# Expert weights issued ahead of the choice of tokens, with three of their high parts made there

## The chip, the cores and the metric

One core of a Trainium2 chip runs the whole kernel. The metric is device time in microseconds (us) of one execution. Engines are named TensorE (PE in the profile, its weight loads PEld), VectorE (DVE), ScalarE (ACT), GpSimd (POOL) and SyncE (SP); a q behind a name is that engine's sequencer, which issues transfers and handles semaphores.

## The reference, cut to what matters

One encoder layer over 1024 sample tokens and 256 prompt tokens, all in float32: projections, gated linear attention, grouped-query attention, and then a mixture of 16 experts in which each expert chooses its tokens. The last part is where the change lies:

```
def _expert_choice_ffn(h, w_router, w_e_gate, w_e_up, w_e_down):
    ...
    aff = jax.nn.softmax((ht @ w_router).astype(jnp.float32), axis=-1)
    gate_vals, idx = lax.top_k(aff.T, cap)
    xe = ht[idx]
    hid = jax.nn.silu(jnp.einsum('ecd,edf->ecf', xe, w_e_gate)) * jnp.einsum('ecd,edf->ecf', xe, w_e_up)
    ye = jnp.einsum('ecf,efd->ecd', hid, w_e_down) * gate_vals[..., None].astype(h.dtype)
    out = jnp.zeros((T, D), ye.dtype).at[idx.reshape(-1)].add(ye.reshape(-1, D))
    ...
```

It is done for each of the two request groups. Each expert takes cap = 128 of the sample tokens and 32 of the prompt tokens; model width is 1024, expert width 2048. The expert weights are 16 x 3 x 8 MB.

## The kernel before, in words

The layer runs as stages one after another, each in a block that all engines enter and leave together. Three of them matter.

`finish_mixer` ends with the transposed affinities `affT` (16 experts x 1280 tokens) in SBUF and the normalised tokens `h2` in memory.

`choose` (L1340) finds the chosen tokens of all experts at once. SP raises the stage's five counters (`ph.start`, L83), waits until VectorE has filled the buffer `vals`, and moves `affT` into it in three pieces, SBUF to SBUF (L1366). VectorE waits for the three landings and then runs 16 rounds of max, max_index and match_replace (L1379, L1381, L1383), each waiting for the one before. After that it builds the lists, TensorE turns them in four transposes (L1416), and VectorE writes the slots: token numbers `slots_i`, gate values `slots_g` (up to L1409). ScalarE and GpSimd do nothing in this stage. The stage ends when all engines arrive, and GpSimd clears its semaphores.

`experts` (L1421) loops over 16 experts. The weights of one expert come in 24 pieces of 1 MB (`UNITS`), in six phases of four: phases 0 and 2 are halves of w_e_gate, 1 and 3 of w_e_up, 4 and 5 of w_e_down. They go round a ring of eight buffers `raw` (`NRAW`), so phases 0 and 1 of expert 0 fill it. The order on each engine is written out by hand:

- SP raises 14 counters, then issues the pieces (L1477). Ahead of a phase it waits for the prompt products of two phases ago (`p_full`, L1471), and ahead of a piece for the split of the piece that held the buffer before (`w_lo`, L1473-1474). For expert 0 these waits are met in phases 0 and 1.
- POOL copies the rows of expert 0 (L1483), waits for the row counter, and gathers 128 and 32 tokens of `h2` by two indirect transfers (L1487). Later it does the same one expert ahead, and adds results to `y` by indirect transfers (L1504).
- A float32 product with the sample tokens is made of three products of rounded parts. ScalarE makes the high part `whl[0]` of a piece (`high`, L1518) up to `LEAD` = 3 pieces ahead, VectorE the low part `whl[1]` (`low`, L1567). Ahead of the loop ScalarE makes high parts 0, 1 and 2, taking turns with the high parts of the turned tokens `xS` (L1557); VectorE does likewise with the low parts (L1614, L1567, L1572).
- TensorE waits for both gathers, turns the tokens in three groups (L1628, L1632), and then, in each phase, makes the prompt products straight from `raw` (L1665, 64 matmuls) and the sample products piece by piece (L1654, 12 matmuls each).

Transfers issued by SP go through one hardware queue (q1 in the profile), those of POOL through a software queue (q0). The only time-critical lines of the set-up that a sentence doesn't give are the stage order in `program`:

```
            choose(nc, affT, cst, slots_i, slots_g, slots_q)
        experts(nc, h2, dram["y"], dram["w_e_gate"], dram["w_e_up"], dram["w_e_down"], slots_i, slots_g, slots_q, cst)
```

Of the kernel before, what the change touches and what calls it, by code (L numbers as in the profile page):

```python
# [8 lines left out]
ACT = mybir.ActivationFunctionType  # L9
# [7 lines left out]
P = 128  # L17
# [12 lines left out]
NE, FF = 16, 2048  # L30
# [1306 lines left out]
        ph.clear()  # L1337


def choose(nc, affT, cst, slots_i, slots_g, slots_q):  # L1340

    with ExitStack() as ctx:
        ph = Phase(nc, ctx, "tk")
        HW, ROWS = TS // 2, 3 * 32
        vals = ph.sb("aff", [ROWS, HW])
        lists = ph.sb("lists", [ROWS, 4, CS])
        idx, offset = ph.sb("idx", [ROWS, CS], U32), ph.sb("offset", [ROWS, 1])  # L1350
        a_first, diff = ph.sb("a_first", [CS, NE]), ph.sb("diff", [CS, NE])
        b_sb = ph.sb("b", [CS, 2, NE])
        quarter = ph.sb("quarter", [P, 1])
        ps = ph.ps("ps", [P, 4, 512])
        moved_in = ph.landed("moved_in")
        step, filled, conv, turned, out = ph.done("step", "filled", "conv", "tp", "out")
        parts = [(0, HW), (HW, TS), (TS, T)]

        with nc.Block() as block:

            @block.sync
            def _(sp):
                ph.start(sp)
                sp.wait_ge(filled, CR + 1)
                for i, (a, b) in enumerate(parts):
                    sp.dma_start(vals[32 * i:32 * i + NE, 0:b - a], affT[:, a:b]).then_inc(moved_in, 16)  # L1366

            @block.vector
            def _(dve):
                dve.memset(vals[:], -1.0).then_inc(filled, 1)  # L1370
                for i, (a, _b) in enumerate(parts):
                    dve.memset(offset[32 * i:32 * i + 32], float(a)).then_inc(filled, 1)
                for j in range(4):
                    dve.memset(quarter[CP * j:CP * j + CP], float(j)).then_inc(filled, 1)
                dve.wait_ge(moved_in, 16 * len(parts))
                for r in range(CS // 8):
                    k, v8 = CR + 3 * r, lists[:, 0, r * 8:r * 8 + 8]
                    dve.wait_ge(step, k)
                    dve.max(v8, vals[:]).then_inc(step, 1)  # L1379
                    dve.wait_ge(step, k + 1)  # L1380
                    dve.max_index(idx[:, r * 8:r * 8 + 8], v8, vals[:]).then_inc(step, 1)  # L1381
                    dve.wait_ge(step, k + 2)
                    dve.match_replace(vals[:], v8, vals[:], -1.0).then_inc(step, 1)  # L1383

                dve.wait_ge(step, CR + 3 * (CS // 8))
                dve.tensor_copy(lists[:, 1], idx[:]).then_inc(conv, 1)
                dve.wait_ge(conv, CR + 1)
                dve.wait_ge(filled, CR + 8)
                dve.tensor_scalar(lists[:, 1], lists[:, 1], offset[:], None, ALU.add).then_inc(conv, 1)
                dve.wait_ge(conv, CR + 2)  # L1390
                dve.tensor_copy(lists[:, 2:4], lists[:, 0:2, ::-1]).then_inc(conv, 1)
                dve.wait_ge(conv, CR + 3)
                for j in range(1, 4):
                    dve.tensor_copy(lists[64:96, 0:2, CP * j:CP * j + CP], lists[64:96, 0:2, 0:CP]).then_inc(conv, 1)
                dve.wait_ge(turned, CR + 4)
                (a_val, a_row), (b_val, b_row) = ([ps[0:CS, j + q, c:c + NE] for q in range(2)] for j, c in ((0, 0), (2, 32)))
                for q, src in enumerate((b_val, b_row)):
                    dve.tensor_copy(b_sb[:, q], src).then_inc(out, 1)
                dve.tensor_copy(slots_g[1][:], ps[:, 0, 64:64 + NE]).then_inc(out, 1)
                dve.tensor_copy(slots_i[1][:], ps[0:CP, 1, 64:64 + NE]).then_inc(out, 1)  # L1400
                dve.tensor_scalar(slots_q[:], ps[:, 1, 64:64 + NE], 4.0, quarter[:], ALU.mult, ALU.add).then_inc(out, 1)
                dve.wait_ge(out, CR + 5)
                dve.tensor_tensor(a_first[:], a_val, b_sb[:, 0], ALU.is_ge).then_inc(out, 1)
                dve.tensor_tensor(slots_g[0][:], a_val, b_sb[:, 0], ALU.max).then_inc(out, 1)
                dve.tensor_tensor(diff[:], a_row, b_sb[:, 1], ALU.subtract).then_inc(out, 1)
                dve.wait_ge(out, CR + 8)
                dve.tensor_tensor(diff[:], diff[:], a_first[:], ALU.mult).then_inc(out, 1)
                dve.wait_ge(out, CR + 9)
                dve.tensor_tensor(slots_i[0][:], diff[:], b_sb[:, 1], ALU.add).then_inc(out, 1)  # L1409
                dve.wait_ge(out, CR + 10)  # L1410

            @block.tensor
            def _(pe):
                pe.wait_ge(conv, CR + 6)
                for j in range(4):
                    pe.transpose(ps[0:CS, j, 0:ROWS], lists[:, j], cst["ident"][0:ROWS, 0:ROWS]).then_inc(turned, 1)  # L1416

        ph.clear()


def experts(nc, h2, y, w_gate, w_up, w_down, slots_i, slots_g, slots_q, cst):  # L1421


    with ExitStack() as ctx:
        ph = Phase(nc, ctx, "ex")
        HF, QW = FF // 2, FF // 8
        UNITS, PHASES, PU = 24, 6, 4
# [12 lines left out]
        gate = [ph.sb(f"gate{j}", [P, 1]) for j in range(2)]  # L1440
        rows_x = [ph.sb(f"rows_x{j}", [n, 1], U32) for j, n in enumerate((CS, CP))]
        rows_y = [ph.sb(f"rows_y{j}", [P, 1], U32) for j in range(2)]
        ps_s, ps_p, ps_t = ph.ps("ps_s", [P, 2, HF]), ph.ps("ps_p", [P, 2, 512]), ph.ps("ps_t", [P, 2, 512])
        w_in, x_in = ph.landed("w_in", NRAW), ph.landed("x_in", 2)
        w_hi, w_lo, u_done, p_full = ph.done("w_hid", "w_lod", "u_done", "p_full")
        act_s, act_p, dve_s, dve_p = ph.done("act_s", "act_p", "dve_s", "dve_p")
# [3 lines left out]
        y_q = y.rearrange("t (c d) -> (t c) d", c=4)  # L1450
        gu_d = [w.rearrange("e (k p) c -> p e k c", p=P) for w in (w_gate, w_up)]
        dn_d = w_down.rearrange("e (k p) c -> p e k c", p=P)

        def experts_of(eng, body):

# [4 lines left out]
        with nc.Block() as block:  # L1460

            @block.sync
            def _(sp):
                ph.start(sp)
                with sp.Fori(0, NE) as e:
                    one = bass.ds(e, 1)
                    for f in range(PHASES):
                        sp.wait_ge(p_full, CR + PHASES * e + f - 1)
                        ph.settle(sp)
                        for i in range(PU):  # L1470
                            j, k = PU * f + i, slice(2 * i, 2 * i + 2)  # L1471
                            sp.wait_ge(w_lo, CR + UNITS * e + j - NRAW + 1)
                            if f < 4:  # L1473
                                src = gu_d[f % 2][:, one, k, f // 2 * HF:(f // 2 + 1) * HF]
                            else:
                                src = dn_d[:, one, (f - 4) * FC + 2 * i:(f - 4) * FC + 2 * i + 2]
                            sp.dma_start(raw[:, j % NRAW], src.rearrange("p e k c -> p (e k) c")).then_inc(w_in[j % NRAW], 16)  # L1477

            @block.gpsimd
            def _(pool):  # L1480
# [32 lines left out]
            def _(act):  # L1513
                def high(e, j):
                    e, j = (e, j) if j < UNITS else (e + 1, j - UNITS)
                    act.wait_ge(w_in[j % NRAW], 16 * (UNITS // NRAW * e + j // NRAW) + 16)
                    act.wait_ge(u_done, CR + UNITS * e + j - NHL + 1)
                    act.activation(whl[0][:, j % NHL], raw[:, j % NRAW], ACT.Copy).then_inc(w_hi, 1)  # L1518
# [32 lines left out]
                                act.activation(yS[:], ps_s[:, 0], ACT.Copy, scale=gate[0][:]).then_inc(act_s, 1)  # L1551

                for r in range(2):
                    if r < LEAD:
                        high(0, r)
                    act.wait_ge(turned, CR + r + 2)
                    act.activation(xS[:, 0, 4 * r:4 * r + 4], ps_t[:, 1 - r].rearrange("p (k t) -> p k t", t=CS), ACT.Copy).then_inc(turn_hi, 1)  # L1557
                for r in range(2, LEAD):
                    high(0, r)
                experts_of(act, body)  # L1560

            @block.vector
# [155 lines left out]
def program(nc, dram):  # L1718

    with ExitStack() as ctx:  # L1720
# [11 lines left out]
        with nc.Block() as block:  # L1732

            @block.sync
            def _(sp):
                sp.dma_start(ident[:], dram["ident"]).then_inc(consts_in, 16)
                sp.wait_ge(consts_in, 16)
# [24 lines left out]
        with ExitStack() as router:  # L1762
            affT = router.enter_context(nc.sbuf_tensor("affT", [NE, T], F32))
            finish_mixer(nc, dram["x"], merged, dram["w_out"], dram["norm_ffn"], dram["w_router"], cst, dram["y"], h2, affT)
            choose(nc, affT, cst, slots_i, slots_g, slots_q)
        experts(nc, h2, dram["y"], dram["w_e_gate"], dram["w_e_up"], dram["w_e_down"], slots_i, slots_g, slots_q, cst)

# [45 lines left out]
```

## Time and profile before

| | |
|---|---|
| median of 3 runs | 3546.83 us (3546.57 to 3550.61) |
| the profiled execution: its own time | 3547.88 us |
| the profiled execution: span from first to last instruction | 3546.3 us |
| mean granted TensorE clock | 0.924 |
| busy share of PE, PEld, DVE, ACT, POOL | 90%, 69%, 49%, 42%, 16% |
| bytes moved | 590 MB, of them 490 MB on SP's queue |
| `choose` begins, its slots are written | about 1991.6 us, 2036.5 us |
| first product of the experts | 2058.07 us |

Times in views are us from the span's start. A row of the timeline is: start, duration, engine, line, operation, output <- inputs, shapes, count, and in brackets how long the engine was idle before it and what released it.

### The profile page before, as it was taken

How to read it: one execution, taken by the hardware profiler on the slowest of the kernel's cores; microseconds unless marked ns; L12 is line 12 of the kernel's file. 1: busy time of each engine (PE TensorE's matmuls, PEld its weight loads, DVE VectorE, ACT ScalarE, POOL GpSimd, SP SyncE). 2: the span in 40 equal slices, each digit the busy share in tenths (PEclk: the TensorE clock that was granted, in tenths of full speed). 3: DMA queues.
4: the chain of work that ended last, by engine and by line, in shares of the span. 5: the costliest groups of instructions: out<-in, count | busy, mean ns of one | idle time of the engine just before them, and what ended most of it. 6: DMA issues, size and time to landing. Idle time of an engine off the chain costs nothing. (4 is left out here: it accounts for less than half of the span.)

```text
span 3546.3 us, 52427 instructions
## 1 busy us (share of the span) xinstructions
PE 3189.3 (90%) x19762; PEld 2456.3 (69%) x19762; DVE 1721.5 (49%) x1734; ACT 1498.4 (42%) x1577; POOL 582.4 (16%) x738
## 2 busy tenths in 40 slices
PE   5999999996997957777969389999999999999998
PEld 4888888874996834444857267777777777777776
DVE  3001010004997135454222566766676667666765
ACT  3111111103665124433124155665566556655654
POOL 0026666300000012222000011111111111110010
PEclk7999999998999966666989699999999999999999
DMA  4233333211001311111444088888888887888884
GB/s 149 73 108 126 104 120 106 88 45 48 18 18 45 113 63 45 45 45 45 145 155 136 37 329 281 288 297 285 281 284 298 287 280 281 286 285 282 287 281 169
DMA packets 186072, 590.22 MB, mean 166 GB/s; under 512 B 14160, under 2 KB 34272, under 8 KB 186000
## 3 DMA queue, kind: packets, MB, share of 16 engines
q1 hardware_dynamic: 152656, 490.20, 38.4%
q0 software_dynamic: 21904, 75.97, 7.3%
q10 hardware_dynamic: 11440, 23.07, 1.9%
q8 instruction: 47, 0.77, 0.1%
q14 instruction: 25, 0.20, 0.0%
HBM read 517.02 MB, written 72.09 MB: 166 GB/s over the span
## 5 line engine op out<-in xcount | busy, mean ns | idle before, releaser
L1567 DVE TENSOR_TENSOR ex_w_lo<-ex_w_raw,ex_w_hi 128x2048 fp32r<-128x2048 f32 x384 | 879.9, 2292 | 450.4 <-ACT ex_w_hi L1518 450.3
L1518 ACT ACTIVATE ex_w_hi<-ex_w_raw 128x2048 fp32r<-128x2048 f32 x384 | 735.5, 1916 | 522.3 <-PE ex_ps_s L1654 467.3
L1654 PE MATMUL ex_ps_s<-ex_w_hi,ex_xS 128*128 128x512 f32 x2048 | 578.2, 395 | 0.2 <-DVE ex_xS L1572 0.2
L1654 PEld LDWEIGHTS ex_ps_s<-ex_w_hi,ex_xS 128*128 128x128 f32 x2048 | 375.9, 188 | 99.7 <-issue 25.9
L358 DVE TENSOR_TENSOR pj_w_lo<-pj_w_raw,pj_w_hi 128x4096 fp32r<-128x4096 f32 x13 | 59.1, 4546 | 567.0 <-ACT pj_w_hi L294 567.0
L1654 PE MATMUL ex_ps_s<-ex_w_lo,ex_xS 128*128 128x512 f32 x1024 | 316.4, 390 | 0.0
L1654 PE MATMUL ex_ps_s<-ex_w_hi,ex_hidS 128*128 128x512 f32 x1024 | 307.9, 403 | 0.0
L119 PE MATMUL pj_ps_chan<-act_hl,pj_w_hi 128*128 128x512 f32 (+1 forms) x1152 | 256.2, 357 | 0.0
L1665 PE MATMUL ex_ps_p<-ex_w_raw,ex_xP 128*32 128x256 f32 x4096 | 235.1, 381 | 0.0
L1504 POOL DMA_INDIRECT y<-ex_ye_s,ex_rows_y x16 | 43.7, 2728 | 1145.6 <-DVE ex_ye_s L1610 1145.6
L108 PE MATMUL pj_ps_tok<-pj_w_hi,act_hl 128*128 128x512 f32 x560 | 219.1, 391 | 2.7 <-DVE act_hl L353 2.7
L1654 PEld LDWEIGHTS ex_ps_s<-ex_w_lo,ex_xS 128*128 128x128 f32 x1024 | 192.2, 188 | 41.4
L110 PE MATMUL pj_ps_tok<-pj_w_hi,act_hl 128*128 128x512 f32 x560 | 218.8, 391 | 0.0
L109 PE MATMUL pj_ps_tok<-pj_w_lo,act_hl 128*128 128x512 f32 x560 | 218.8, 391 | 0.0
L1654 PEld LDWEIGHTS ex_ps_s<-ex_w_hi,ex_hidS 128*128 128x128 f32 x1024 | 182.8, 188 | 46.7 <-issue 13.2
L119 PEld LDWEIGHTS pj_ps_chan<-act_hl,pj_w_hi 128*128 128x128 f32 x1152 | 191.3, 188 | 34.1
L1665 PEld LDWEIGHTS ex_ps_p<-ex_w_raw,ex_xP 128*32 128x32 f32 x4096 | 126.7, 110 | 100.1 <-issue 23.4
L299 ACT ACTIVATE pj_stage<-pj_ps_tok 128x512 f32<-128x512 f32 x70 | 41.9, 599 | 308.5 <-PE pj_ps_tok L110 308.5
L1103 PE MATMUL gl_ps<-gl_v,gl_k_hat_turned 64*128 64x256 f32 x288 | 128.5, 708 | 38.4 <-DVE gl_states L1040 22.6
L1654 PE MATMUL ex_ps_s<-ex_w_lo,ex_hidS 128*128 128x512 f32 x512 | 159.5, 393 | 0.0
L299 ACT ACTIVATE pj_stage<-pj_ps_chan 128x512 f32<-128x512 f32 (+1 forms) x72 | 35.3, 525 | 287.3 <-PE pj_ps_chan L119 243.6
L119 PE MATMUL pj_ps_chan<-act_hl,pj_w_lo 128*128 128x512 f32 (+1 forms) x576 | 143.4, 357 | 0.0
(254 smaller groups left out, 5013.8 us busy)
## 6 DMA issues: line engine op xcount, KB each, us to landing
ex_w_raw<-w_e_gate SPq DMA_DIRECT2D x128, 1024.0 KB, 11.4
ex_w_raw<-w_e_up SPq DMA_DIRECT2D x128, 1024.0 KB, 12.3
ex_w_raw<-w_e_down SPq DMA_DIRECT2D x128, 1024.0 KB, 8.5
pj_w_raw<-w_cols ACTq DMA_DIRECT2D x11, 2048.0 KB, 8.8
proj_t<-pj_stage SPq DMA_DIRECT2D x70, 256.0 KB, 2.0
proj_c<-pj_stage SPq DMA_DIRECT2D x48, 256.0 KB, 2.1
pj_gamma<-proj_t POOLq DMA_DIRECT2D x20, 320.0 KB, 3.3
proj_t<-pj_gamma POOLq DMA_DIRECT2D x20, 320.0 KB, 2.5
```

What stands on the lines that cost most here:

```text
L108: pe.matmul(out, a[0], b[0], start=first, stop=False)
L109: pe.matmul(out, a[0], b[1], start=False, stop=False)
L110: return pe.matmul(out, a[1], b[0], start=False, stop=last)
L119: mm = pe.matmul(banks[:, c, 0:b - a], w(part, k), act(other, k, a, b), start=(k == 0 and part == other), stop=(k == KC - 1 and part == 1))
L299: act.activation(stage[:, s, 0:width], src, ACT.Copy).then_inc(p_out, 1)
L358: dve.tensor_tensor(wlo[:, s], raw[:, s], whi[:, s].bitcast(F32), ALU.subtract).then_inc(w_lo, 1)
L1103: pe.matmul(u_ps[n % 2], khT[rows, c // 2], v[rows, c // 2], start=True, stop=True).then_inc(u_full, 1)
L1504: pool.indirect_dma_start(dst, bass.IndirectOffsetOnAxis(ap=rows_y[j][:, 0:1], axis=0), src[:], None, compute_op=ALU.add).then_inc(scatter ...
L1518: act.activation(whl[0][:, j % NHL], raw[:, j % NRAW], ACT.Copy).then_inc(w_hi, 1)
L1567: dve.tensor_tensor(whl[1][:, j % NHL], raw[:, j % NRAW], whl[0][:, j % NHL].bitcast(F32), ALU.subtract).then_inc(w_lo, 1)
L1654: mm = pe.matmul(ps_s[:, s, c:c + 512], x(part, k), whl[w][:, j % NHL, kk, c:c + 512], start=k == 0 and part + w == 0, stop=k == 2 * PU - ...
L1665: mm = pe.matmul(ps_p[CP * c:CP * c + CP, f % 2, 0:QW], x(k, c), raw[:, j % NRAW, k % 2, QW * c:QW * c + QW], start=k == 0, stop=k == 2 * ...
```

## The change

The allocation of the experts' tiles and semaphores now comes first, and `choose` is called from inside `experts`, between these and the PSUM tiles. In the block of `choose`, SP raises the choice's counters, then the experts' 14, then issues the eight pieces of phases 0 and 1 of expert 0, and only then waits for the filled buffer and issues the three moves of `affT`. ScalarE, which had nothing to do in that block, makes the high parts of pieces 0, 1 and 2 there as they land. In the experts' block SP begins with phase 2 of expert 0 (written out) and loops over experts 1 to 15; ScalarE's prologue keeps the two high parts of the tokens alone.

```
-def choose(nc, affT, cst, slots_i, slots_g, slots_q):
+def choose(nc, affT, cst, slots_i, slots_g, slots_q, start_weights, first_high):
...
             def _(sp):
                 ph.start(sp)
+                start_weights(sp)
                 sp.wait_ge(filled, CR + 1)
                 for i, (a, b) in enumerate(parts):
                     sp.dma_start(vals[32 * i:32 * i + NE, 0:b - a], affT[:, a:b]).then_inc(moved_in, 16)
...
+            @block.scalar
+            def _(act):
+                first_high(act)
+
...
-def experts(nc, h2, y, w_gate, w_up, w_down, slots_i, slots_g, slots_q, cst):
+def experts(nc, affT, h2, y, w_gate, w_up, w_down, slots_i, slots_g, slots_q, cst):
...
-        ps_s, ps_p, ps_t = ph.ps("ps_s", [P, 2, HF]), ph.ps("ps_p", [P, 2, 512]), ph.ps("ps_t", [P, 2, 512])
...
+        def start_weights(sp):
+            ph.start(sp)
+            for j in range(NRAW):
+                f, k = j // PU, slice(2 * (j % PU), 2 * (j % PU) + 2)
+                sp.dma_start(raw[:, j], gu_d[f][:, 0:1, k, 0:HF].rearrange("p e k c -> p (e k) c")).then_inc(w_in[j], 16)
+
+        def first_high(act):
+            for j in range(LEAD):
+                act.wait_ge(w_in[j], 16)
+                act.activation(whl[0][:, j], raw[:, j], ACT.Copy).then_inc(w_hi, 1)
+
+        choose(nc, affT, cst, slots_i, slots_g, slots_q, start_weights, first_high)
+        ps_s, ps_p, ps_t = ph.ps("ps_s", [P, 2, HF]), ph.ps("ps_p", [P, 2, 512]), ph.ps("ps_t", [P, 2, 512])
...
             def _(sp):
-                ph.start(sp)
-                with sp.Fori(0, NE) as e:
+                def phases(e, which):
                     one = bass.ds(e, 1)
-                    for f in range(PHASES):
+                    for f in which:
...
+                phases(0, range(NRAW // PU, PHASES))
+                with sp.Fori(1, NE) as e:
+                    phases(e, range(PHASES))
...
                 for r in range(2):
-                    if r < LEAD:
-                        high(0, r)
                     act.wait_ge(turned, CR + r + 2)
                     act.activation(xS[:, 0, 4 * r:4 * r + 4], ps_t[:, 1 - r].rearrange("p (k t) -> p k t", t=CS), ACT.Copy).then_inc(turn_hi, 1)
-                for r in range(2, LEAD):
-                    high(0, r)
                 experts_of(act, body)
...
-            choose(nc, affT, cst, slots_i, slots_g, slots_q)
-        experts(nc, h2, dram["y"], dram["w_e_gate"], dram["w_e_up"], dram["w_e_down"], slots_i, slots_g, slots_q, cst)
+            experts(nc, affT, h2, dram["y"], dram["w_e_gate"], dram["w_e_up"], dram["w_e_down"], slots_i, slots_g, slots_q, cst)
```

## Rows read from the trace of the kernel before

**Rows 1.** The chain that ended last, in order of time (start us, us, what).

```profile
2040.38 9.99 DMA ex_xe<-h,ex_rows_x
...
2058.07 11.16 PE ex_ps_s L1654 x48
2069.23 3.59 PE ex_ps_p L1665 x64
2072.82 11.10 PE ex_ps_s L1654 x48
```

**Rows 2.** The timeline at the start of the choice of tokens.

```profile
1992.28 2.41 SPq L1366 DMA_DIRECT2D tk_aff<-affT  x3
...
1995.95 0.69 DVE L1379 MAX8 tk_lists<-tk_aff 96x8 f32<-96x512 f32 x1 [3.01 <-DMA tk_aff<-affT]
```

**Rows 3.** The timeline from the end of the choice to expert 0.

```profile
2036.35 0.17 DVE L1409 TENSOR_TENSOR slots_i<-tk_diff,tk_b 128x16 uint32<-128x16 f32 x1
...
2038.75 2.64 SPq L1477 DMA_DIRECT2D ex_w_raw<-w_e_gate  x4
2039.02 1.05 POOL L1487 DMA_INDIRECT ex_xe<-h,ex_rows_x  x1 [1.22 <-SPq L83]
...
2041.71 8.18 SPq L1477 DMA_DIRECT2D ex_w_raw<-w_e_up  x4
2045.66 1.91 ACT L1518 ACTIVATE ex_w_hi<-ex_w_raw 128x2048 fp32r<-128x2048 f32 x1 [54.85 <-DMA ex_w_raw<-w_e_gate]
...
2050.50 1.03 PE L1628 MATMUL ex_ps_t<-identity,ex_xe 32*128 32x32 f32 x8 [15.47 <-DMA ex_xe<-h,ex_rows_x]
...
2053.36 4.48 PE L1665 MATMUL ex_ps_p<-ex_w_raw,ex_xP 128*32 128x256 f32 x64
...
2055.04 2.29 DVE L1567 TENSOR_TENSOR ex_w_lo<-ex_w_raw,ex_w_hi 128x2048 fp32r<-128x2048 f32 x1 [0.25 <-ACT ex_w_hi L1518]
...
2055.19 3.00 POOL L1487 DMA_INDIRECT ex_xe<-h,ex_rows_x  x1 [0.83 <-POOL ex_rows_x L1483]
```

**Rows 4.** Source L83, SP, 1991 to 1992.2 us: the choice's counters.

```profile
L83 SPq EVENT_SEMAPHORE  x5: 17/17/17, 1991.6 to 1991.8; - x5
```

**Rows 5.** Bursts of four weights, tile view (ns min/median/max, first, last start), and 2125-2131 us.

```profile
L1477 SPq DMA_DIRECT2D ex_w_raw<-w_e_gate x4: 373/373/797, 2210.9 to 2212.8; - x4
...
DMA to landing us min/median/max: 6.8/9.6/12.5
...
DMA to landing us min/median/max: 5.2/8.1/12.6
...
2125.00:2131.00 6.00, 6.00 (x38) 4.56 (x40) 5.34 (x5) 4.39 (x5) 0.00 (x0) 1.00 1.03 418
```

The first landing line is that of the four loads above it, the second that of four loads of w_e_down issued from 2087.8 us; the last row ends with the granted clock, the DMA share and GB/s.

**Rows 6.** Linear attention: loads on SP's queue, tile views, 1325 to 1330.5 us.

```profile
L867 SPq DMA_DIRECT2D gl_qk<-proj_c x2: 346/348/350, 1328.4 to 1328.9; - x2
...
DMA to landing us min/median/max: 4.6/5.1/5.6
...
L872 SPq DMA_DIRECT2D gl_bias<-b_gk_f x1: 447/447/447, 1330.0 to 1330.0; - x1
...
DMA to landing us min/median/max: 4.3/4.3/4.3
```

**Rows 7.** POOL's transfers: all gathers, direct loads, and the last two scatters.

```profile
DMA to landing us min/median/max: 8.7/9.8/11.2
...
at_q_in<-proj_t POOLq DMA_DIRECT2D x10, 512.0 KB, 3.9
...
3533.76 1.59 POOL L1504 DMA_INDIRECT y<-ex_ye_s,ex_rows_y  x1 [72.45 <-DVE ex_ye_s L1610]
3535.65 1.55 POOL L1504 DMA_INDIRECT y<-ex_ye_p,ex_rows_y  x1 [0.30 <-issue]
...
y<-ex_ye_p,ex_rows_y POOLq DMA_INDIRECT x1, 4.9
```

The first line is that of tile ex_xe over the whole span (32 gathers); the last that of the transfers from 3530 us on.

**Rows 8.** Busy times from 2054 to 2056 us; granted clock third from the end.

```profile
2054.00:2056.00 2.00, 2.00 (x35) 0.94 (x28) 1.75 (x3) 2.00 (x3) 1.17 (x3) 0.73 1.01 403
```

## The prediction

> **What bounds it now.** I read the chain of waits first. From 2058 us to the end it is one engine: the products of expert 0's first quarter start at 2058.07 us, take 11.16 us as all later ones do (11.10), and TensorE never waits again [rows 1]. So in the last 1488 us no transfer and no other engine sets the time; whatever this change does is the movement of one instant, the start of the first expert product. The piece ahead of it in that chain is a transfer, the gather of expert 0's tokens, 9.99 us long [rows 1].
>
> Next I read the timeline, first at the start of the choice. SP issues the three moves of affT into VectorE's buffer from 1992.28 to 1994.69, and the first maximum starts at 1995.95, released by their landing [rows 2]. From there to 2036.5 VectorE works through one dependent chain (48 steps of search, then the selection), so the choice is as late as the moves are. ScalarE is idle all that time: the first weight copy of the experts ends a wait of 54.85 us [rows 3].
>
> Then the same view around the start of the experts. The slots are written at 2036.35; POOL copies expert 0's rows and issues the two gathers at 2039.02 and 2040.38; SP begins 8 MB of weights at 2038.75; the gathers land just before TensorE's first transpose at 2050.50; turning the tokens, splitting weights and the prompt products fill the 7.57 us to 2058.07 [rows 1, 3]. What is to be seen is that weights and gather share the wires, and that the gather is waited for, not the weights: the first weight was copied at 2045.66, with TensorE still idle.
>
> **Part by part.** *SP.* Before its wait and its moves, SP now raises the experts' 14 counters and issues eight 1 MB loads. The five increments of the choice run from 1991.6 to 1991.8, 0.05 to 0.06 us each [rows 4]; 19 of them and the first issue put the first weight at about 1992.8, when nothing else is on the queue.
>
> The load itself: a burst of four such loads on an idle queue, issued from 2210.9 to 2212.8, had its first landing 6.8 us after its issue and its last 12.5 us after its own [rows 5]. So the four took 14.4 us, that is 6.8 and then 2.53 per MB; while full, the queue moved 418 GB/s [rows 5]. Eight MB on an idle queue: 6.8 + 7 x 2.53 = 24.5 us. The loads of w_e_down begin quicker (first landing 5.2) [rows 5], which gives 5.2 + 17.7 = 22.9 as the lower end; for the upper I allow 1 us, which is 0.4 MB of stray transfers at that rate: 25.5. For HBM loads the Trainium skill (DMA: Bandwidth & Descriptors, Where 436 GB/s comes from) holds that the memory's share of about 358 GB/s per core binds, not the ports; the trace disagrees, with its 418 over 6 us. By that figure 8.39 MB would last 23.4 us instead of some 20, an estimate, and the sum below would be 3 us larger.
>
> The three moves stand behind this on the same queue. What that costs is seen in the linear-attention stage: a 0.5 KB load, issued at 1330.0 behind two of 640 KB, landed after 4.3 us, with the larger one issued 1.1 us before it (1328.9, 5.6 us) to 0.3 us [rows 6]; the moves themselves, with nothing ahead of them, are in 1.3 us after the last was issued [rows 2]. The small load did not overtake. So the moves land with the last weight, plus or minus 0.8; I take plus 0.4. SP's own stall adds nothing on top: the eight issues took 2038.75 to 2049.89, 11.1 us, because the later ones were held back [rows 3], and the moves' 2.41 us after that end some 14 us after the start, before the eighth MB is in. That gives 1992.8 + 24.5 + 0.4 = 2017.7 in place of 1995.9: **the choice starts 21.8 us later** (from 1992.7 + 22.9 - 0.8, 18.9 later, to 1992.9 + 25.5 + 0.8, 23.3 later). Queued behind the moves are all of VectorE's chain, then TensorE's four transposes, the slots, the rows and the gather; nothing of them overlaps with the wait.
>
> *ScalarE.* Three copies of 1.9 us [rows 3] run as weights land, from 2000 to about 2007, in the idle stretch. Their cost is nothing; without that cover it would be 5.7 us.
>
> *Start of the experts.* The eight issues and 14 increments go from here. POOL's gather waited 1.22 us, the increments being the last releaser; the second expert's gather, with no SP to wait for, also stood 0.83 us behind its row copies [rows 3], so 0.4 us is won.
>
> The gather now has the wires alone: the weights landed 19 us before the slots exist, and the next loads wait for the first prompt products. In the kernel before both are in 11.3 us after the first issue (2039.02 to 2050.36). All 32 gathers share the wires with weights, median 9.8 [rows 7], so the price alone is not shown. From below: direct 512 KB loads by POOL, 3.9 us from issue [rows 7]; the second gather starts 1.36 later, so no less than 4.5 us for both. From above: the last two scatters, alone on the wires, the second issued 1.89 us after the first and landing 4.9 us later, 6.8 in all [rows 7]; each adds to what is there and issues in about 1.6 us where the gather took 1.05. I take 5.6, the scatters less that issue time: they are the nearest form. **Gain 5.7 us** (4.5 to 6.8).
>
> *From gather to first product.* VectorE waited 0.25 us for ScalarE's second weight copy before it could split that weight and the second half of the tokens [rows 3]. With three copies done it does not. But the prompt products run from 2053.36 to 2057.84 whatever it does, so I take 0.1 us (0 to 0.25).
>
> *Clock.* TensorE's granted clock averages 0.73 over 2054 to 2056 [rows 8]: it rose from its lower level to the full one near 2055.1, 4.6 us after TensorE went to work. It will again stand idle first and start cold. If the rise came later, the first prompt products would lengthen from 4.48 us to at most twice the 3.59 of the next ones [rows 1], 7.2 us; an earlier rise wins nothing, as VectorE's order ends when they do now. I take 0, with +2.7 as the end.
>
> *Nothing:* the peeled loop of SP keeps waits and order from phase 2 of expert 0 on; later allocation of the PSUM tiles moves no instruction.
>
> **Sum.** +21.8 - 0.4 - 5.7 - 0.1 = **+15.6 us**. The profiled execution took 3547.88 (span 3546.3 and 1.6 around it), 1.05 above the median 3546.83; on the median the sum gives **3562**. The ends are 18.9 - 7.5 = +11 and 23.3 - 4.9 + 2.7 = +21, so 3558 to 3568.
>
> **Rivals.** *The moves are not held by the weights* (not slower). Each engine would have to serve the small packets past what it holds. Then the moves cost only SP's own issue time: 11.1 us if it is held back as now, 5 us if the eight go at the 0.62 us of an unhindered one. Less the 6.2 us won, that is +4.9 down to -1.2: 3546 to 3552, inside 0.2% either way. The landings of [rows 6] speak against it. It decides below a delay of 13.3 us. The Trainium skill (DMA: Bandwidth & Descriptors, Queues, rings and completion order) says that completion is not in order per issuing engine, as data descriptors carry no barrier; by that rule this rival could happen; the trace shows no more of it than those 0.3 us. Chance 0.08.
>
> *The gather is no faster alone.* Then its 9.8 us are its own latency (scattered rows) and only 0.5 us is won: +21.3, 3568. For it: 32 gathers within 8.7 to 11.2 [rows 7]. Against: the lone scatter's 6.8 us for two. Chance 0.12.
>
> *The early load hides fully.* This would be so if the choice did not wait for its moves, or they were issued first; the code has them after, and the first maximum is released by them [rows 2]. It would give 3546.8 - 6.2 = 3541, within 0.2%. Chance 0.02.
>
> **How the numbers follow.** A measurement of this kernel can tell about 0.2%, 7.1 us, from no change. My forecast, slower by 11 to 21 us, has 0.76; the slow gather 0.12; the two cases without delay 0.10, nearly all inside 0.2%; 0.02 is left for a larger gain. So faster 0.02, same 0.09, slower 0.89. The range takes the forecast's bounds and the slow gather: 3557 to 3569.
>
> **What would show it.** In the changed profile: weights issued near 1993; the moves landing, and the first maximum starting, near 2017.7; the search unchanged at 48 steps and some 37 us; slots near 2058; the gather landing about 5.6 us after its first issue; the first product near 2074; each later quarter still 11.1 us. A first maximum before 2009 would make the forecast wrong, as would a gather under 4 us or over 9, or a TensorE that waits again after its first product.

## The result, and the profile after

The changed kernel took 3563.82 us, median of 6 runs (3561.55 to 3565.14), beside 3548.49 for the kernel before; the ratio is 1.0043, with a 95% interval of 1.0032 to 1.0055. So it is slower by 15.3 us on the medians, and by 16.0 us from span to span of the two profiled executions (3562.3 and 3546.3). The forecast was 3562, slower. (SP's waits ahead of a phase and a piece, placed above at L1471 to L1474, stand at L1468 and L1472.)

The timeline of the changed kernel from the choice to the first expert products:

```profile
1990.14 0.27 ACT L1233 ACTIVATE affT<-fm_ps_a 16x128 f32<-16x128 f32 x1 [0.94 <-PE fm_ps_a L1311]
...
1992.30 2.21 SPq L1462 DMA_DIRECT2D ex_w_raw<-w_e_gate  x4
1994.55 6.33 SPq L1462 DMA_DIRECT2D ex_w_raw<-w_e_up  x4
1999.23 1.91 ACT L1467 ACTIVATE ex_w_hi<-ex_w_raw 128x2048 fp32r<-128x2048 f32 x1 [8.82 <-DMA ex_w_raw<-w_e_gate]
2000.92 4.02 SPq L1367 DMA_DIRECT2D tk_aff<-affT  x3
...
2017.83 0.69 DVE L1380 MAX8 tk_lists<-tk_aff 96x8 f32<-96x512 f32 x1 [25.29 <-DMA tk_aff<-affT]
...
2058.24 0.18 DVE L1410 TENSOR_TENSOR slots_i<-tk_diff,tk_b 128x16 uint32<-128x16 f32 x1
...
2060.76 1.05 POOL L1508 DMA_INDIRECT ex_xe<-h,ex_rows_x  x1 [0.92 <-POOL ex_rows_x L1504]
...
2065.89 1.03 PE L1645 MATMUL ex_ps_t<-identity,ex_xe 32*128 32x32 f32 x8 [8.97 <-DMA ex_xe<-h,ex_rows_x]
...
2068.75 5.13 PE L1682 MATMUL ex_ps_p<-ex_w_raw,ex_xP 128*32 128x256 f32 x64
...
2073.81 0.73 PE L1671 MATMUL ex_ps_s<-ex_w_hi,ex_xS 128*128 128x512 f32 x2
```

The two executions do not reach the choice at the same instant. The last copy of `affT` is the common mark; in the timeline of the kernel before it is this row:

```profile
1990.54 0.27 ACT L1233 ACTIVATE affT<-fm_ps_a 16x128 f32<-16x128 f32 x1 [0.94 <-PE fm_ps_a L1311]
```

From that mark the first maximum went from 5.41 us [rows 2] to 27.69. This is the row to look at: VectorE stands idle for 25.29 us until the moves of `affT` are in. SP issued them only when it had the eight weights out, from 2000.92, and they then waited for the megabytes ahead of them. The tile view of the moves has their issue and their way:

```profile
L1367 SPq DMA_DIRECT2D tk_aff<-affT x3: 588/1044/2306, 2000.9 to 2004.4; - x3
...
DMA to landing us min/median/max: 13.5/13.8/15.7
```

The eighth load, issued at 1998.57, landed 18.7 us later, at 2017.3; the moves came in from 2016.6 to 2017.8, beside it. The search itself is as long as it was: slots at 40.40 us after the first maximum before [rows 2, 3], 40.41 after.

The chain of waits after, from the gather on (start, duration, what):

```profile
2062.11 3.64 DMA ex_xe<-h,ex_rows_x
...
2068.82 5.07 PE ex_ps_p L1682 x64
2073.88 11.10 PE ex_ps_s L1671 x48
2084.99 3.59 PE ex_ps_p L1682 x64
2088.58 11.10 PE ex_ps_s L1671 x48
```

The gather's piece of 9.99 us [rows 1] is now 3.64, and from the first product on the rows repeat those of before: TensorE alone, 11.10 and 3.59. Nothing is won or lost from 2073.8 to the last product.

### The profile page after: what moved, and what is told of

It reads as the page before. It is cut to its first block and busy times, and to the rows that moved or that the text cites. A ratio compares the mean times of both kernels' runs of the same rounds, so it can differ in the third digit from the quotient of the medians.

```text
span 3562.3 us, 52353 instructions
## 1 busy us (share of the span) xinstructions
PE 3191.4 (90%) x19762; PEld 2458.7 (69%) x19762; DVE 1721.5 (48%) x1734; ACT 1498.9 (42%) x1577; POOL 582.0 (16%) x738
```

## The experiments

The theory: the moves are held by what stands ahead in SP's queue, and what is won is the gather, which has the wires to itself. Rivals: that traffic as such delays the choice, in any order; that early weights and high parts are themselves worth time. The stages of every kernel, in us from the last copy of `affT`, worked out from the rows of their timelines:

| kernel | first maximum | slots written | gather issued | first transpose | first product |
|---|---|---|---|---|---|
| before | 5.4 | 46.0 | 48.5 | 60.0 | 67.5 |
| after: 8 MB ahead of the moves | 27.7 | 68.3 | 70.6 | 75.8 | 83.7 |
| moves first, then 8 MB | 4.9 | 45.5 | 47.6 | 52.9 | 61.3 |
| 8 MB first, moves on ScalarE's queue | 10.2 | 50.8 | 52.9 | 58.2 | 66.2 |
| 4 MB, moves, 4 MB | 18.1 | 58.7 | 60.8 | 66.0 | 73.7 |
| moves, 4 MB; 4 MB in the experts' block | 4.9 | 45.5 | 47.6 | 59.4 | 67.7 |
| moves first, 8 MB, no early high parts | 4.9 | 45.5 | 47.6 | 52.8 | 60.8 |
| moves first, again | 4.9 | 45.5 | 47.6 | 52.7 | 60.2 |

**Moves first.** The edit, against the changed kernel:

```
                 ph.start(sp)
-                start_weights(sp)
                 sp.wait_ge(filled, CR + 1)
                 for i, (a, b) in enumerate(parts):
                     sp.dma_start(vals[32 * i:32 * i + NE, 0:b - a], affT[:, a:b]).then_inc(moved_in, 16)
+                start_weights(sp)
```

> The moves are issued first, the experts' counters and the 8 MB behind them. Theory (the moves are held in SP's queue, and the gain is the gather with empty wires): first maximum near 1996, slots near 2036.4, gather in 5.0 us from its first issue, first product near 2052; 6 us less than before (ratio 0.998). Rival (traffic as such slows the choice, in whatever order it is issued): first maximum or the 48 steps late by 5 us or more, and no gain.

Its timeline:

```profile
1990.08 0.27 ACT L1233 ACTIVATE affT<-fm_ps_a 16x128 f32<-16x128 f32 x1 [0.94 <-PE fm_ps_a L1311]
...
1991.82 1.88 SPq L1366 DMA_DIRECT2D tk_aff<-affT  x3
...
1994.58 2.46 SPq L1462 DMA_DIRECT2D ex_w_raw<-w_e_gate  x4
1994.97 0.69 DVE L1380 MAX8 tk_lists<-tk_aff 96x8 f32<-96x512 f32 x1 [2.48 <-DMA tk_aff<-affT]
...
1997.08 6.28 SPq L1462 DMA_DIRECT2D ex_w_raw<-w_e_up  x4
...
2035.38 0.17 DVE L1410 TENSOR_TENSOR slots_i<-tk_diff,tk_b 128x16 uint32<-128x16 f32 x1
...
2037.69 1.05 POOL L1508 DMA_INDIRECT ex_xe<-h,ex_rows_x  x1 [0.92 <-POOL ex_rows_x L1504]
...
2042.96 1.03 PE L1645 MATMUL ex_ps_t<-identity,ex_xe 32*128 32x32 f32 x8 [8.90 <-DMA ex_xe<-h,ex_rows_x]
...
2045.81 5.63 PE L1682 MATMUL ex_ps_p<-ex_w_raw,ex_xP 128*32 128x256 f32 x64
...
2051.38 0.72 PE L1671 MATMUL ex_ps_s<-ex_w_hi,ex_xS 128*128 128x512 f32 x2
```

3543.67 us against 3547.63, ratio 0.9984 (0.9975 to 0.9993). The same 8 MB in the same stage, only behind the moves, and the whole delay is gone: the first maximum comes 4.9 us after the mark, and the search under that traffic takes the 40.41 us it takes without (1994.97 to 2035.38). The rival that traffic as such slows the choice falls. The gather is in 5.1 us after its first issue (the transposes start at 5.27), and the first product comes 6.2 us sooner than before; on the medians the gain is 4.0 us.

**Moves on another queue.** SP issues its weights first, as in the changed kernel; ScalarE issues the moves:

```
                 start_weights(sp)
-                sp.wait_ge(filled, CR + 1)
-                for i, (a, b) in enumerate(parts):
-                    sp.dma_start(vals[32 * i:32 * i + NE, 0:b - a], affT[:, a:b]).then_inc(moved_in, 16)
...
             def _(act):
+                act.wait_ge(filled, CR + 1)
+                for i, (a, b) in enumerate(parts):
+                    act.dma_start(vals[32 * i:32 * i + NE, 0:b - a], affT[:, a:b]).then_inc(moved_in, 16)
                 first_high(act)
```

> Weights first on SP as in the changed kernel, but ScalarE issues the three moves on its own queue. Theory (a queue holds what stands behind in it): first maximum between 1996 and 1999, first product 2052 to 2055, 3 to 6 us less than before. Rival (the engines and wires are taken, whatever the queue): first maximum near 2018 again, 15 us more than before.

3545.89 us, ratio 0.9997 (0.9988 to 1.0006): no difference from before. Its timeline, and the landings of its moves in the tile view:

```profile
1988.80 0.27 ACT L1233 ACTIVATE affT<-fm_ps_a 16x128 f32<-16x128 f32 x1 [0.94 <-PE fm_ps_a L1311]
...
1990.63 2.24 ACTq L1414 DMA_DIRECT2D tk_aff<-affT  x3
1991.05 3.02 SPq L1462 DMA_DIRECT2D ex_w_raw<-w_e_gate  x4
...
1999.02 0.69 DVE L1377 MAX8 tk_lists<-tk_aff 96x8 f32<-96x512 f32 x1 [7.72 <-DMA tk_aff<-affT]
...
2054.97 0.74 PE L1671 MATMUL ex_ps_s<-ex_w_hi,ex_xS 128*128 128x512 f32 x2
...
DMA to landing us min/median/max: 2.2/6.5/6.8
```

The delay falls from 22.3 to 4.8 us (10.2 less 5.4), so the first maximum is not held to 2018 whatever the queue. The other 17.5 us are the order within SP's queue, and a good part of them is late issue: the last move goes out 3.4 us after the mark here (1992.2), 14.3 in the changed kernel (2004.4). The 4.8 are a part the theory had not priced: the two moves issued while weights were in flight took 6.5 and 6.8 us, where with nothing ahead they take 1.8 to 2.5 in the kernel before and 1.8 to 2.0 in the one with the late half, below. I expected 3 to 6 us less than before and got 1.4 in the trace; that size was a miss. What this run leaves open is a second queue beside a full one: when these two moves went out, SP had issued one and two of its eight loads. The Trainium skill (DMA: Bandwidth & Descriptors, Queues, rings and completion order) has each transfer engine serve its queues in turn, packet by packet; the trace does not contradict it, as the last move was in by 1999.0 and the second load, issued before that move, at 2000.3, but no run here shows the turns.

**Four ahead, four behind.**

```
-                start_weights(sp)
+                start_weights(sp, 0, 4)
...
                     sp.dma_start(vals[32 * i:32 * i + NE, 0:b - a], affT[:, a:b]).then_inc(moved_in, 16)
+                start_weights(sp, 4, 8)
...
-        def start_weights(sp):
-            ph.start(sp)
-            for j in range(NRAW):
+        def start_weights(sp, a, b):
+            if a == 0:
+                ph.start(sp)
+            for j in range(a, b):
```

> 4 MB ahead of the moves, 4 MB behind them. Theory: the delay goes by the MB ahead, 2.53 us each, so the first maximum is 10.1 us sooner than in the changed kernel, near 2007.7; gather still 5 us; first product near 2063.7; 5 to 6 us more than before. Rival (all traffic counts, or a fixed stall): first maximum still near 2017, 15 us more than before.

```profile
1994.22 0.27 ACT L1233 ACTIVATE affT<-fm_ps_a 16x128 f32<-16x128 f32 x1 [0.94 <-PE fm_ps_a L1311]
...
2012.31 0.69 DVE L1381 MAX8 tk_lists<-tk_aff 96x8 f32<-96x512 f32 x1 [15.67 <-DMA tk_aff<-affT]
...
2067.91 0.73 PE L1673 MATMUL ex_ps_s<-ex_w_hi,ex_xS 128*128 128x512 f32 x2
...
DMA to landing us min/median/max: 11.5/12.1/12.1
```

(The last line is that of the moves, from the tile view.)

3554.87 us, ratio 1.0018 (1.0008 to 1.0027). The first maximum is 9.6 us sooner than with 8 MB ahead (18.1 against 27.7), 2.4 us per MB where 2.53 were expected; the first product is 6.2 us later than before, where 5 to 6 were expected. The delay goes by what stands ahead, not by all that is issued: SP issued the other 4 MB right behind the moves, from 2000.85. By the tile views the last load ahead landed at 2011.7, the moves from 2010.7 to 2012.3, and the first load behind them near 2014.4. So the moves keep their place in the queue, to about 1 us.

**The gather under traffic.** Moves first, but phase 1's pieces again in the experts' block:

```
         def start_weights(sp):
             ph.start(sp)
-            for j in range(NRAW):
+            for j in range(PU):
...
-                phases(0, range(NRAW // PU, PHASES))
+                phases(0, range(1, PHASES))
```

> Moves first, then 4 MB in the choice; the other 4 MB at the start of the experts' block, as before. Theory (what is won is the gather without traffic): gather again 9 to 11 us from its first issue, first product 2056 to 2058, 0 to 2 us less than before. Rival (what is won is early weights and high parts): first product near 2052, 6 us less than before, the gather no matter.

```profile
1989.50 0.27 ACT L1233 ACTIVATE affT<-fm_ps_a 16x128 f32<-16x128 f32 x1 [0.94 <-PE fm_ps_a L1311]
...
2035.93 2.41 SPq L1494 DMA_DIRECT2D ex_w_raw<-w_e_up  x4
2037.11 1.05 POOL L1508 DMA_INDIRECT ex_xe<-h,ex_rows_x  x1 [0.92 <-POOL ex_rows_x L1504]
...
2048.91 1.03 PE L1645 MATMUL ex_ps_t<-identity,ex_xe 32*128 32x32 f32 x8 [15.44 <-DMA ex_xe<-h,ex_rows_x]
...
2057.19 0.73 PE L1671 MATMUL ex_ps_s<-ex_w_hi,ex_xS 128*128 128x512 f32 x2
...
DMA to landing us min/median/max: 1.8/1.9/2.0
```

(The last line is that of the moves, from the tile view.) 3551.32 us, ratio 1.0005 (0.9996 to 1.0014): no gain, where 0 to 2 us were expected. The first half of the first expert's gate weights and all three high parts are early, and yet the first product stands where it stood, 67.7 us after the mark: the gather takes 11.8 us to the transposes instead of 5.3. So early weights without empty wires win nothing, and the rival falls. The other half, empty wires without early weights, was not run, and the kernel before speaks against its winning as much. There the four loads of phase 0, issued from 2038.75 to 2040.67, landed at 2045.7, 2050.6, 2053.3 and 2055.8 (tile view), and the prompt products, begun at 2053.36 [rows 3], need all four. A gather 6 us sooner would have met weights still on their way. By these rows, though no run shows it, the gain takes both: wires that are empty for the gather, and weights that are there when it is in.

**The three high parts.** The kernel with the moves first, ScalarE's high parts back in the experts' block:

```
         def first_high(act):
-            for j in range(LEAD):
-                act.wait_ge(w_in[j], 16)
-                act.activation(whl[0][:, j], raw[:, j], ACT.Copy).then_inc(w_hi, 1)
+            pass
...
                 for r in range(2):
+                    if r < LEAD:
+                        high(0, r)
                     act.wait_ge(turned, CR + r + 2)
...
+                for r in range(2, LEAD):
+                    high(0, r)
```

> As the kernel with the moves first, but ScalarE makes its three high parts in the experts' block, between the tokens' ones, as before the change. Theory (the high parts hide behind the prompt products): VectorE waits some 0.25 us once, first product as with early high parts to 0.3 us, ratio to before 0.998 again. Rival (the early high parts carry part of the gain): first product 2 to 6 us later, no gain against before.

> The kernel with the moves first once more, beside the one without early high parts on the same chip: ratio to before 0.998, first product within 0.3 us of the other one when both are taken from the last copy of affT, but for the moment at which TensorE's clock rises.

```profile
2050.61 2.29 DVE L1586 TENSOR_TENSOR ex_w_lo<-ex_w_raw,ex_w_hi 128x2048 fp32r<-128x2048 f32 x1 [0.25 <-ACT ex_w_hi L1537]
```

On one chip: 3541.57 us without (0.9978, 0.9969 to 0.9987) and 3540.61 with (0.9974, 0.9964 to 0.9984), against 3548.82 before. In the timeline of the kernel without early high parts VectorE waits its 0.25 us again, the row above, and that is all. The first product is at 60.8 us without, 60.2 and 61.3 in the two executions with. The 0.6 us to the first of these is more than the 0.3 expected, and goes with the moment at which TensorE's clock rises (next section). A like case is the kernel with the moves on ScalarE's queue, whose high parts are early; the clock is third from the end, without early high parts first, then that kernel:

```profile
2052.00:2054.00 2.00, 2.00 (x40) 0.96 (x32) 2.00 (x3) 1.98 (x2) 1.75 (x1) 0.97 0.00 0
```

```profile
2052.00:2054.00 2.00, 2.00 (x32) 1.05 (x28) 2.00 (x3) 1.77 (x1) 2.00 (x1) 0.75 0.00 0
```

In both the clock rose 6.0 us after the first transpose (near 2052.1 and 2053.0), and in both the first product came 8.0 us after it (table). So at a like clock the early high parts are worth nothing that shows. In the kernel before, where the rise came earliest, TensorE did wait for VectorE's parts, 0.23 us:

```profile
2058.07 0.73 PE L1654 MATMUL ex_ps_s<-ex_w_hi,ex_xS 128*128 128x512 f32 x2 [0.23 <-DVE ex_xS L1572]
```

That much at most could be won there. The kernel with the moves first beats the kernel before in both series, by 4.0 and 8.2 us on the medians.

## Why the prediction was right, step by step

- *Start of the load*: 2.2 us after the mark, as forecast (1992.8 less 1990.54 is 2.3).
- *Eight MB on an idle queue*: with the moves, forecast 24.9 us from the first issue, measured 25.5 (1992.30 to 2017.83). In between the wires carried 404 GB/s:

```profile
2000.00:2016.00 16.00, 0.00 (x0) 0.00 (x0) 0.00 (x0) 4.95 (x3) 0.00 (x0) 0.50 1.01 404
```

  This row (the windows view of the changed kernel, GB/s last) again stands above the some 358 per core that the Trainium skill (DMA: Bandwidth & Descriptors, Where 436 GB/s comes from) says bind HBM loads, and the 3 us more that came of that figure did not appear.
- *Delay of the choice*: forecast 21.8, measured 22.3 (27.69 less 5.41). The moves were held; the first rival, that they slip past, is refuted by the row of the first maximum and by the kernel with four megabytes ahead.
- *POOL's wait*: forecast 0.4. From slots to gather it is 2.52 us instead of 2.67, so 0.15; with the moves first 2.31, so 0.36. Its idle row reads 0.92 behind its own copies, much as foreseen.
- *Gather*: forecast 5.6 us from the first issue, a gain of 5.7; measured 5.0 (2060.76 to the end of the chain's piece at 2065.75), a gain of 6.35. The lone scatter was the right neighbour, but still too dear. The rival of the slow gather is refuted. (The prediction has the weights in 19 us ahead of the slots; that takes the slots of the kernel before. They were in at 2017.3, some 41 us ahead of the slots at 2058.4.)
- *From transposes to first product*: forecast 0.1 sooner, measured 0.35 later, 7.92 us instead of 7.57. The clock is the term that I put at 0 with an end at +2.7. The windows view shows its rise (third column from the end; changed kernel, then the two executions of the kernel with the moves first):

```profile
2070.00:2072.00 2.00, 2.00 (x28) 0.95 (x24) 2.00 (x2) 1.99 (x2) 1.42 (x1) 0.55 0.01 4
2072.00:2074.00 2.00, 2.00 (x37) 1.01 (x30) 2.00 (x3) 0.68 (x1) 1.69 (x2) 1.00 0.10 12
```

```profile
2048.00:2050.00 2.00, 2.00 (x28) 0.96 (x24) 2.00 (x3) 1.74 (x1) 2.00 (x1) 0.53 0.00 0
2050.00:2052.00 2.00, 2.00 (x31) 1.12 (x24) 2.00 (x2) 0.41 (x1) 1.70 (x2) 1.00 0.44 80
```

```profile
2046.00:2048.00 2.00, 2.00 (x36) 1.01 (x32) 2.00 (x1) 1.99 (x2) 1.69 (x1) 0.83 0.00 0
```

  With 0.50 at the lower level and 1.00 at the full one, a mean of 0.55 over 2070 to 2072 puts the rise near 2071.8, 5.9 us after TensorE went to work; 0.53 puts it near 2049.9, 6.9 us after, and 0.83 near 2046.7, 5.1 us after. It was 4.6 before [rows 8]. The first prompt products take 5.13, 5.63 and 4.71 us for that, instead of 4.48 [rows 3]. As two executions of one kernel differ by 1.8 us in the rise and 0.9 in these products, the 0.35 measured here is no cost that can be put down to the change.

The sum measured: 22.3 - 0.15 - 6.35 + 0.35 = 16.1 us, which is also the shift of the first product from the mark (67.5 to 83.7). The forecast sum was 15.6. The mechanism was right in every step. The delay, POOL's wait and the way to the first product came out 0.5, 0.25 and 0.45 us dearer than forecast, the gather 0.65 cheaper, so a part of the closeness is luck; so is that the medians' 15.3 lies nearer to the forecast than the trace's 16.1, as the six runs of each kernel spread over 3.6 and 5.2 us.

## What to carry to other kernels

A small transfer that the critical chain waits for must not stand behind a large one in its queue: ask of every prefetch what is issued after it on the same queue, and who waits for that. Here the same 8 MB cost 16 us ahead of 80 KB of moves; behind them they won 6 to 7 us in the traces, 4 and 8 on the medians of two series. And look for what a prefetch clears out of the way as well as for what it brings: in the kernel before TensorE waited for the gather that shared the wires with the weights, and the weights came just in time behind it.

## What the runs showed that I had not expected

Another queue was only part of a remedy. With the first loads going out on SP's queue, moves of at most 32 KB on ScalarE's took 6.5 and 6.8 us instead of 1.8 to 2.5; with all eight loads ahead it was not tried. TensorE's clock rose between 4.6 and 6.9 us after it went back to work in the eight executions. In the two of the kernel with the moves first it was 5.1 and 6.9 us, and the time from the first transpose to the first product 7.5 and 8.4; why the rise differs was not tried.
